# Gate products of four merge groups moved into the differential attention, and no block pick for the first two sparse chunks

## The edit

The gate products of groups 0, 1, 2 and 7 are made in the differential attention: 512 matmuls of 512 columns, in 64 units of 8, spread evenly over the batches from the 15th on. VectorE copies each unit from PSUM to an f32 tile, which is stored to a DRAM tensor (16 MB in all); the merge of those groups loads it in the place of the gate weights, and ScalarE's tanh reads it from SBUF. The two banks for the units come from the third pair of score banks, so the scores have two pairs left and wait for the item two back. In the sparse attention, chunks 0 and 1 no longer compute block importances, the top 16, the selection's transpose and its copies; their selected steps start as soon as the other branches of their head are closed. The merge pieces are spread anew, the branch products of the four groups get a bank per branch, and the first loads of the feed-forward network are issued by the merge's place in the tail.

```diff
+EARLY = (0, 1, 2, 7)
+
+
+def gate_plan(nbatch):
+
+    units = [(dc, i, gi) for dc in range(8) for i in range(2) for gi in range(len(EARLY))]
+    first, width = 14, nbatch - 10 - 14
+    at = {}
+    end = []
+    for j in range(8 * len(units)):
+        b = first + j * width // (8 * len(units))
+        at.setdefault(b, []).append((j // 8, j % 8))
+        if j % 8 == 7:
+            end.append(b)
+    return units, at, end
...
+    gx = [cf.t(BF16, 8, 512) for _ in EARLY]
+    gw = [cf.t(BF16, 16, 128) for _ in range(2)]
+    gst = [cf.t(F32, 512) for _ in range(2)]
...
+    gc_at = {2 * gend[u] + 2: u for u in range(ngu)}
+    gw_at = {2 * gend[8 * (dc - 1) - 1] + 2: dc for dc in range(2, 8)}
...
+        def load_gw(dc):
+            h.dma_start(out=gw[dc % 2], in_=c.wmg_d[dc, :, 0:16, :]).then_inc(gw_ld[dc % 2], 16)
+
+        h.wait_ge(qt_pe, len(ropes))
+        h.wait_ge(sq_a, NT)
+        load_gw(0)
+        load_gw(1)
         qm = qg = qn = qc = 0
         for n in range(nslots):
+            if n in gw_at:
+                h.wait_ge(gu_pe, 8 * (gw_at[n] - 1))
+                load_gw(gw_at[n])
...
+        h.wait_ge(pj_pe, nu)
+        h.wait_ge(add_p, len(ropes))
+        for gi, G in enumerate(EARLY):
+            h.dma_start(out=gx[gi], in_=c.xTn_s[G]).then_inc(gx_ld[gi], 16)
+        for n in range(nslots):
+            if n in yc_at:
+                h.wait_ge(yc_v, yc_at[n] + 1)
+                store_ya(h, yc_at[n])
+            if n in gc_at:
+                u = gc_at[n]
+                dc, i, gi = gunits[u]
+                h.wait_ge(gc_v, u + 1)
+                h.dma_start(out=c.gt_s[gi, dc, :, i], in_=gst[u % 2]).then_inc(gt_st[u % 2], 16)
...
-                if i >= 3:
-                    kind, x = items[i - 3]
+                if i >= 2:
+                    kind, x = items[i - 2]
...
-                B = pr((0, 1, 3)[i % 3])
+                B = pr(i % 2)
...
+            for u, k in gmm_at.get(b, []):
+                dc, i, gi = gunits[u]
+                if k == 0:
+                    if i == 0 and gi == 0:
+                        h.wait_ge(gw_ld[dc % 2], 16 * (dc // 2 + 1))
+                    if dc == 0 and i == 0:
+                        h.wait_ge(gx_ld[gi], 16)
+                    wait_pos(h, gc_v, u - 1)
+                ins = h.matmul(bk(6 + u % 2), gw[dc % 2][:, 8 * i + k, :], gx[gi][:, k, :], start=k == 0, stop=k == 7, skip_group_check=True)
+                if k == 7:
+                    ins.then_inc(gu_pe, 1)
...
-            src = pr((0, 1, 3)[spos[n] % 3])
+            src = pr(spos[n] % 2)
...
+            if n in gc_at:
+                u = gc_at[n]
+                wait_pos(h, gt_st[u % 2], 16 * (u // 2))
+                h.tensor_copy(out=gst[u % 2], in_=bk(6 + u % 2))._wait_ge(gu_pe, u + 1).then_inc(gc_v, 1)
...
+FULL = 2
...
+            if last and key[1] == CMP and (key[2], key[3]) == (3, 1) and key[0] >= FULL:
...
+        if C < FULL:
+            j = A.head()["j"]
+            return all(closes.get((C, br, j, g), 9999) < n + VLAG for br in (CMP, WIN) for g in range(2))
...
+            elif b["C"] == a["C"]:
+                cb = True
...
+                if G not in EARLY:
+                    atoms += [("g", G, dc, i, q, 4) for q in range(4)]
...
+        size = [6 if at[0] == "t" else 4 if at[0] == "y" and G in EARLY else 2 for at in atoms]
...
+            G, dc = divmod(n, 8)
             wait_pos(h, y_pe, 2 * (n - 1))
-            h.dma_start(out=wm[n % 2], in_=c.wm_s[n % 8]).then_inc(wm_ld[n % 2], 16)
+            wait_pos(h, tan_a, 2 * (n - 1))
+            if G in EARLY:
+                h.dma_start(out=gpre[n % 2], in_=c.gt_s[EARLY.index(G), dc]).then_inc(wm_ld[n % 2], 16)
+            else:
+                h.dma_start(out=wm[n % 2][:, 0:16, :], in_=c.wm_s[dc, :, 0:16]).then_inc(wm_ld[n % 2], 16)
+            h.dma_start(out=wm[n % 2][:, 16:24, :], in_=c.wm_s[dc, :, 16:24]).then_inc(wm_ld[n % 2], 16)
...
+                            if (C, j, g) not in started and C >= FULL:
                                 started.add((C, j, g))
-                                h.wait_ge(selq_v, 8 * C + 2 * j + g + 1)
+                                h.wait_ge(selq_v, 8 * (C - FULL) + 2 * j + g + 1)
...
+                        ins = h.matmul(bk(6 + y if G in EARLY else 7), wm[N % 2][:, 16 + 4 * y + k, :], (yag, ybT)[y][:, k, :], start=k == 0, stop=k == 3, skip_group_check=True)
...
+                    if G in EARLY:
+                        h.activation(out=th[y], in_=gpre[N % 2][:, y], func=AF.Tanh, scale=0.5)._wait_ge(wm_ld[N % 2], 32 * (N // 2 + 1)).then_inc(tan_a, 1)
+                    else:
+                        h.activation(out=th[y], in_=bk(6), func=AF.Tanh, scale=0.5)._wait_ge(gt_pe, 16 * late_before[G] + 2 * x + y + 1).then_inc(tan_a, 1)
...
+                if C >= FULL:
+                    wait_pos(h, imp_p, ch["ncmp"] - 1)
+                    h.tensor_tensor(out=tmi[ch["ncmp"] % 2][:, :, 1:64], in0=Ov[:, :, 65:128], in1=r[:, 0:4].unsqueeze(2).broadcast_to([128, 4, 63]),
+                                    op=ALU.mult).then_inc(tmi_v, 1)
```

More of the change, by code:

```diff
@@ L220, in front_diff_stage @@
     qkTs = [qkT_all[:, hd] for hd in range(4)]
+    nbatch = max(max(batch) + 1, (ni + 1) // 2)
+    gunits, gmm_at, gend = gate_plan(nbatch)
+    ngu = len(gunits)
     cf = Carver(c.arena, c.arena_b, mark)
@@ L271, in front_diff_stage @@
     ya_st = [sem("dya_st0"), sem("dya_st1")]
+    gx_ld = [sem(f"dgx_ld{i}") for i in range(len(EARLY))]
+    gw_ld = [sem("dgw_ld0"), sem("dgw_ld1")]
+    gu_pe = sem("dgu_pe")
+    gc_v = sem("dgc_v")
+    gt_st = [sem("dgt_st0"), sem("dgt_st1")]
     nk = len(cbatch)
@@ L418, in sync @@
         h.wait_ge(xTn_st[1], 16 * (NG // 2))
-        for y in range(nk // 4 - 1):
-            h.wait_ge(yc_v, y + 1)
-            store_ya(h, y)
+        h.wait_ge(pj_pe, nu)
[11 more added lines that the diff above has]
+                h.dma_start(out=c.gt_s[gi, dc, :, i], in_=gst[u % 2]).then_inc(gt_st[u % 2], 16)
     def tensor(h):
@@ L468, in tensor @@
         seen = 0
-        for b in range(max(max(batch) + 1, (ni + 1) // 2)):
+        for b in range(nbatch):
             for i in range(2 * b, min(2 * b + 2, ni)):
-                if i >= 3:
-                    kind, x = items[i - 3]
+                if i >= 2:
+                    kind, x = items[i - 2]
                     if kind == "s":
@@ L493, in tensor @@
                 if kind == "y":
-                    transpose_y(h, y, bkb((0, 2, 6)[i % 3]))
+                    transpose_y(h, y, bkb(2 * (i % 2)))
             if b == 0:
@@ L795, in sync @@
     def sync(h):
+        h.wait_ge(c.dgu_pe, c.ngu)
         for g in range(2):
             h.dma_start(out=xg[g], in_=c.xTn_s[g]).then_inc(xg_ld[g], 16)
+        h.wait_ge(c.dgt_st[0], 16 * (c.ngu // 2))
+        h.wait_ge(c.dgt_st[1], 16 * (c.ngu // 2))
         h.wait_ge(c.dyc_v, ny)
@@ L831, in tensor @@
             if t == 2:
+                h.wait_ge(c.dgc_v, c.ngu)
                 c.transpose_y(h, ny - 1, bkb(7))
@@ L1091, in nsa_steps @@
     opened = {}
+    closes = {}
     def place(lane, st, n):
@@ L1123, in emit @@
             pv_at.setdefault(at, []).append(dict(st=st, key=key, g=g, bank=lane.bank[key], first=first, last=last))
-            if last and key[1] == CMP and (key[2], key[3]) == (3, 1):
+            if last:
+                closes[key] = at
+            if last and key[1] == CMP and (key[2], key[3]) == (3, 1) and key[0] >= FULL:
                 info[key[0]]["top"] = at + 4
@@ L1226, in nsa_steps @@
                 base += 3 if br == CMP else 2
-                ncmp += br == CMP
+                ncmp += br == CMP and C >= FULL
                 nadd += br != CMP
@@ L1235, in nsa_steps @@
                     info[C]["wslot"] = n
+    place_of = {ch["key"]: ch["k"] for ch in chains}
+    assert all(place_of[C, CMP, j, g] < place_of[C, WIN, j, g] < place_of[C, SEL, j, g] for C in range(NG) for j in range(4) for g in range(2))
     return slots, pv_at, chains, unit_at, info
@@ L1253, in merge_plan @@
             for i in range(2):
-                atoms += [("g", G, dc, i, q, 4) for q in range(4)]
+                if G not in EARLY:
+                    atoms += [("g", G, dc, i, q, 4) for q in range(4)]
                 atoms += [("y", G, dc, i, q, 2) for q in range(2)]
@@ L1270, in merge_plan @@
             pe.setdefault(n, []).append(at)
+            if at[0] == "y" and at[4] == 0 and G in EARLY:
+                done.setdefault(n, []).append(("g",) + at[1:4])
             if at[4] == at[5] - 1:
@@ L1305, in nsa_att_stage @@
     wm = [cv.t(BF16, 24, 128) for _ in range(2)]
+    gpre = [w[:, 0:16, :].rearrange("p a b -> p (a b)").bitcast(F32).rearrange("p (a b) -> p a b", a=2) for w in wm]
     xg = cv.t(BF16, 8, 512)
@@ L1353, in nsa_att_stage @@
     steps, pv_at, chains, unit_at, info = nsa_steps(NG)
+    late_before = [sum(1 for x in range(G) if x not in EARLY) for G in range(NG + 1)]
```

(51 more changed lines are left out.)

27 lines of the change are left out of this document (12 added, 15 removed).

## The computation

```python
y_a = rms_norm(differential_attention(dq, dk, dv, lam), subln_g) * 0.8 @ w_branch_a   # 4 heads, 2 score maps each, causal
# sparse attention, 8 heads in 2 key groups: three branches, added with gates
o_c: softmax over 255 compressed keys (blocks of 32, stride 16)
imp = sum over the heads of a group of the compressed probabilities, on 64 blocks of 64 keys
imp = where(first, own or previous block, 1e9, imp); blocks after the query: -1e30
idx = top_k(imp, 16); o_s: causal softmax over the keys of those 16 blocks
o_w: softmax over the last 512 keys
y_b = (g0 * o_c + g1 * o_s + g2 * o_w) @ w_branch_b
mg = sigmoid(u @ w_in[:, last 2048])                       # the merge gates
h = x + (mg[:, :1024] * y_a + mg[:, 1024:] * y_b) @ w_out
out = rms_norm(h + swiglu(rms_norm(h)))
```

## The kernel as it stood

| what | value |
|---|---|
| time, median of 3 | 2994.32 us |
| span of the profiled execution, slowest core | 2990.7 us |
| spans of the 8 cores | 2978.4 to 2990.7 us |
| mean granted clock of TensorE, dies 0 and 1 | 0.982, 0.982 |
| TensorE busy | 2778.7 us (93%) |
| ScalarE busy | 1647.0 us (55%) |
| VectorE busy | 1353.0 us (45%) |
| GpSimd busy | 633.6 us (21%) |
| chain that ended last | TensorE 73%, ScalarE 9%, VectorE 8% |

### Profiler output for the unedited kernel

The page is one execution under the profiler, slowest core; times in us unless marked ns, Lnnn a source line. Parts: engine busy times, 40 slices in busy tenths (PEclk is TensorE's granted clock), DMA queues, the critical chain, the costliest instruction groups (busy, mean ns, idle before and its releaser), DMA issues.

```text
span 2990.7 us, 63006 instructions; the slowest of 8 cores (2978.4 to 2990.7 us)
## 1 busy us (share of the span) xinstructions
PE 2778.7 (93%) x23526; PEld 1543.3 (52%) x23526; DVE 1353.0 (45%) x3547; ACT 1647.0 (55%) x2130; POOL 633.6 (21%) x986
## 2 busy tenths in 40 slices
PE   6998999889996899999999999989999999999997
PEld 3556666666555455555555555544444444444443
DVE  6664444445985776555554443233222222222222
ACT  4649999998665566677778898941110110110110
POOL 5651111112223443333322222010000000000000
PEclk9999999999998899999999999999999999999998
DMA  7425434131223244534332222245453353453441
GB/s 177 138 85 79 76 69 71 29 66 43 78 71 102 63 135 112 161 114 126 112 97 89 89 76 93 86 163 198 155 183 134 134 183 127 141 175 128 141 151 60
DMA packets 95334, 336.92 MB, mean 113 GB/s; under 512 B 16481, under 2 KB 26978, under 8 KB 89570
## 3 DMA queue, kind: packets, MB, share of 16 engines
q1 hardware_dynamic: 81682, 276.96, 27.7%
q0 software_dynamic: 13360, 55.94, 9.7%
HBM read 313.29 MB, written 82.31 MB: 132 GB/s over the span
## 4 chain that ended last, share of the span: by engine, by line
PE 73%; ACT 9%; DVE 8%; issue 7%; DMA 1%; POOL 1%; DVEq 0%; ACTq 0%; POOLq 0%; SPq 0%
PE pair L1870 20%; PE pair L1882 10%; ACT arena L579 7%; PE pair L1599 6%; PE pair L1559 6%; PE pair L1581 5%; PE pair L458 5%; PE pair L844 5%; PE pair L1609 3%; PE pair L1628 3%; PE pair L520 2%; PE pair L488 1%; PE pair L1554 1%; ACT arena L1664 1%; DVE arena L1713 1%
## 5 line engine op out<-in xcount | busy, mean ns | idle before, releaser
L1664 ACT ACTIVATE arena<-pair 128x1024 bf16<-128x1024 f32 (+2 forms) x744 | 735.7, 1006 | 220.7 <-PE pair L1559 115.6
L1870 PE MATMUL pair<-arena 128*128 128x512 bf16 x2816 | 610.8, 380 | 0.0
L1889 ACT ACTIVATE arena<-pair 128x512 f32<-128x512 f32 x176 | 105.1, 597 | 768.5 <-PE pair L1870 768.5
L579 ACT ACTIVATE arena<-pair 128x1024 bf16<-128x1024 f32 (+1 forms) x544 | 489.2, 1113 | 17.2 <-PE pair L488 17.0
L1870 PEld LDWEIGHTS pair<-arena 128*128 128x128 bf16 x2816 | 276.0, 98 | 333.2 <-issue 2.2
L1581 PEld LDWEIGHTS pair<-arena 128*128 128x128 bf16 x5808 | 277.6, 99 | 191.6 <-issue 75.2
L1581 PE MATMUL pair<-arena 128*128 128x65 bf16 (+1 forms) x5808 | 310.1, 197 | 48.5 <-DVE arena L1697 30.3
L1559 PE MATMUL pair<-arena 128*128 128x512 bf16 (+3 forms) x1152 | 323.2, 368 | 10.6 <-ACT arena L1664 9.4
L1904 DVE TENSOR_TENSOR arena<-arena,pair 128x512 bf16<-128x512 f32 x176 | 121.1, 688 | 466.0 <-ACT arena L1889 466.0
L1882 PE MATMUL pair<-arena 128*128 128x512 bf16 x1408 | 305.2, 379 | 0.0
L520 PE MATMUL pair<-arena 128*128 128x129 bf16 x4224 | 293.4, 221 | 11.1 <-DVE arena L670 5.0
(11 more groups left out here) (185 smaller groups left out, 3059.4 us busy)
## 6 DMA issues: line engine op xcount, KB each, us to landing
arena<-wgu_s SPq DMA_DIRECT2D x176, 512.0 KB, 4.5
arena<-wm_s SPq DMA_DIRECT2D x64, 768.0 KB, 4.4
arena<-x SPq DMA_DIRECT2D x64, 512.0 KB, 5.1
arena<-xTn_s SPq DMA_DIRECT2D x16, 1024.0 KB, 5.9
h_s<-arena SPq DMA_DIRECT2D x32, 512.0 KB, 3.5
arena<-h_s SPq DMA_DIRECT2D x32, 512.0 KB, 5.1
y<-arena POOLq DMA_DIRECT2D x32, 512.0 KB, 3.6
wgu_s<-w_gu POOLq DMA_DIRECT2D x22, 512.0 KB, 5.6
```

Of the source, the lines that this page charges most:

```text
L579: h.activation(out=pbuf[n % NP].rearrange("p (s q) -> p s q", s=2)[:, :, 0:w], in_=src.rearrange("p (s q) -> p s q", s=2)[:, :, 0:w], func ...
L1664: h.activation(out=dst, in_=src, func=AF.Exp, scale=0.125)._wait_ge(qk_pe, s["e"] + 1).then_inc(ex_a, 1)
L1870: ins = h.matmul(bk(4 + 2 * (j % 2) + i), wr[J % 4][:, i, k, :], hT[G % 2][:, :, k, :], start=k == 0, stop=k == 7, skip_group_check=True)
```

## Expected

The prediction took ScalarE to pace the differential attention, TensorE becoming its limit with the gates, and TensorE to limit the sparse attention. 2994 + 45 - 75 - 10 - 15 = 2939 us, predicted as 2940, range 2895 to 2992 us.

## Measured

Slower: a run takes 1.4% more time than it did.

The changed kernel takes 3037.23 us (median of 4 runs, 3032.84 to 3338.38) against 2994.07 us for the kernel before on the same chip: ratio 1.0142, 95% interval [1.0124, 1.0161]. It is slower, by 43 us. Some executions of most of these kernels fell into a slower state of the chip, in which the cores of one die, sometimes of both, show a lower clock; ratios here leave them out, and of two experiments whose medians lie there the profiled execution's time is given.

What follows compares the result with a forecast made beforehand.

Steps and rivals of the forecast that it cites:

- +45 us in the differential attention: Differential attention: the stage grows by 45 us, 40 us for added gate matmuls and 5 us for the score pair given up.
- -100 in the sparse one: Sparse attention: 100 us saved, from 75 for removed gate matmuls, 10 in the tail and 15 without the pick.
- the 5 us for giving up the third of the pairs: Differential attention: 5 us added because a score product now waits for the exponential two items back.
- a typical batch on TensorE, 2.0 us with the gates: Differential attention: a batch with 16 value products, 1.56 us, plus 0.43 us of gates, making TensorE the limit.
- the 40 us forecast: Differential attention: 512 gate matmuls, 111 us, lengthen it by (2.0 - 1.85) times 272 batches, 40 us.
- the copies fit for nothing: Differential attention: the 64 copies fit into VectorE, half idle there, with no time charged.
- 75 had been forecast: Sparse attention, groups 0 to 2: 384 fewer gate matmuls are 83 us; 75 us counted, since ScalarE then comes close.
- The 15 us: Sparse attention, chunks 0 and 1: no wait for top-k, transposed selection and its copies saves 15 us.
- 10 had been forecast: Tail, group 7's merge: its 128 products are 28 us, but loads take over, so 10 us saved.
- The forecast's strongest way to end slower: Differential attention: with two score pairs ScalarE and TensorE wait for each other, +165 us against 100 saved: 3059 us.

## Review

### Why the prediction was wrong

The forecast was a gain of 54 us, to 2940 us with a range up to 2992; measured is a loss of 43 us, to 3037 us. By stages it said +45 us in the differential attention and -100 in the sparse one; the traces show +120.7 and -83.9. Stage times are of each profiled execution's slowest core.

**The main cause: the third pair of score banks.** The step that failed is the 5 us for giving up the third of the pairs of PSUM banks in which score products wait for their exponential. The kernel before with two pairs of score banks, and nothing else changed, takes 3066.9 us, 72 us more; its differential attention goes from 508.8 to 577.2 us, +68.4, which is over half of the change's 120.7 us and more than the whole kernel lost. The forecast had compared a typical batch on TensorE, 2.0 us with the gates, with ScalarE's mean of 1.85 us. But batches hold 6 to 24 value products, some items transpose outputs, and a chunk's end waits for a mask or a copy. With three pairs ScalarE has a finished score in hand across a long batch: it idled 17.2 us ahead of its 544 exponentials. With two its idle time rose to 73.1 us, and to 118.2 in the changed kernel, while TensorE's score products waited 63.6 us for exponentials with two pairs alone, against 23.1 before: one engine waits at a long batch, the other at a short one. How the 68.4 us divide is known only in part. With the value products split around the second score product the stage took 556.7 us, 20.5 less, so their queueing in TensorE's order behind a score product that waits is part of it. The clock is likely another: with two pairs alone TensorE spent 44 us of the stage at 1.2 GHz, against 7 before and 14 with the split, worth at most half of the difference in each case (an estimate: 19 us of the 68.4, 15 us of the 20.5).

The order of the steps matters for the shares. With the gate matmuls alone and three pairs the stage took 564.5 us, and from there to the changed kernel are 65.0 us more, of which the copies, stores and loads can have up to 17. So the pair is worth 48 to 68 us, and the gate matmuls 35 to 56.

**The gate products cost more than the 40 us forecast, but far less than their length.** The forecast put 111 us of matmuls into the stage and charged 40. With the third pair kept, they cost 55.7 us (564.5 us), so this term too was short, by 16 us. With two pairs, the last seven of every eight cost 35.2 us for 97 us of streaming (629.5 against 594.3 us), while the time at 1.2 GHz fell from 51 to 17 us, which hides up to 17 us of their cost. So TensorE did have room, though its busy share of 91% hid it. The weight loads stand idle for 0.21 us between the score products and the value products behind them in most batches, and the recorded ends of the score products cover that gap, so it is part of what fills that share. The Trainium skill (TensorEngine Tiling (Array Packing), Key Properties) says that changing the tiling mode drains TensorE; the change from 64-row score products to 128-row value products here stands at those gaps, in agreement.

**A term was missing.** Copies, stores, loads and the first 64 of the matmuls cost 17.1 us in the stage (594.3 us against 577.2 with two pairs alone), where the forecast had the copies fit for nothing. Which of them it is, no run shows.

**The gates taken out of groups 0, 1 and 2 were worth well under half of the forecast.** The step was that TensorE is the limit there, since it was 95.9 us busy in 100. The changed kernel with the pick (the choice of 16 key blocks for each query) put back in chunks 0 and 1 gains 27.2 us for 384 fewer matmuls, once the tail is taken off, where 75 had been forecast (31.1 by medians over eight cores). The kernel before with 336 of these matmuls left out, and nothing else touched, gains 28.4 us for 73 us of streaming. So the new merge isn't at fault: TensorE was not the limit for the whole of its busy time there. In the changed kernel it is 82 to 83 us busy in 100 between 1200 and 1400 us, with ScalarE at 72 to 79 and VectorE at 61 to 67, so no engine's sum binds; that the relay from score product to exponential to mask to value product does is likely, but no run shows it. The clock takes a small part: with the 336 matmuls left out TensorE spent 89 us of this stage at 1.2 GHz, against 73 before (medians over eight cores), worth at most 8 us.

**Dropping the pick was worth more than forecast.** The 15 us counted only part of TensorE's idle time between 950 and 1000 us and gave the rest to the compression; but the compression's last product stands at 923.6 us. With the pick put back in chunks 0 and 1 the sparse attention is 39.9 us longer (1089.6 against 1049.7 us), 34.1 by the medians over eight cores. Without it the selected steps of these chunks start between the others and fill their waits: the first selected score product comes 22.7 us after the compression's last product (1047.1 to 1069.8), before it was 55.8 us (923.6 to 979.4). TensorE also spent less of the stage at 1.2 GHz without the pick, 58 us against 96 (medians over eight cores), so up to 19 us of the gain are the clock's.

**The tail gave 20.7 us where 10 had been forecast.** From the last selected score product to the feed-forward network it went from 84.6 to 63.9 us. The limit named, the loads, shows in the waits of the kernel after between 2025 and 2100 us; the size was off. Here ScalarE's tanh of the gates (L1758) and TensorE's branch products (L1715) wait for loads (us, times, longest):

```profile
ACT arena L1758 <- DMA arena<-wm_s: 16.8, 5, 5.2
PE pair L1715 <- DMA arena<-wm_s: 13.5, 5, 5.0
```

The sum as measured: two pairs +68.4; copies, stores, loads and 64 matmuls +17.1; the other 448 matmuls +35.2; gates out of groups 0 to 2 -27.2; the tail with the early gates -16.8; no pick -39.9; start and other stages +3.8. Together that is +40.6 us, the difference of the spans. It is one order of adding the steps up; in another order they would share it out otherwise.

The forecast's strongest way to end slower named the wait in both directions between two engines with two pairs. That mechanism is what happened, but its price was not: it added the gates in full and half of the same again, 165 us, while the stage grew by 120.7, over half of it without any gate. That its time, 3059 us, came within 22 us of the measured one is in part luck: it had too much on both sides, for it also counted 100 us as saved where 83.9 were. Slower by over 2% had a chance of 0.05; the measured 1.4% fell into the band within 2%, which had 0.54, but beyond the range's upper end of 2992 us.

### What to carry to other kernels

Room read as the difference of two engines' mean times is only to be had while buffers level the batches: before a buffer is given up for it, ask how uneven the batches are and what else takes a slot, and price the lost buffer alone by a run. Here the third score pair was worth 48 to 68 us, by the order of the steps, against 35 to 56 us for the gate products themselves. And an engine that is 95% busy in short bursts need not be the limit; leaving out part of its work, with every wait kept, tells in one run what moving it can bring.

### What the runs showed that was not expected

- A stage in which ScalarE was 97% busy took 111 us of extra TensorE work for 55.7 us with three score pairs, while the loss of one pair with no work added cost 68.4 us.
- Where TensorE waited more, it had less of its clock. Of the differential attention it spent, on each execution's slowest core, 7 us at 1.2 GHz before, 44 us with two pairs alone, 17 us with two pairs and the gates, and 10 us with three pairs and the gates. So work that fills waits pays part of its own cost back.
- The same exponential has a mean of 1113 ns back to back and 998 ns when ScalarE often idles ahead of it, yet the 544 are busy 489.2 us in the first case and 508.7 us in the second: the longer records overlap.
